# Layer-norm products and map scaling moved from GpSimd to VectorE, with five small moves in the order of the work

**Profiler page.** How to read it: one execution, slowest core, us unless ns; L and a number is a source line. 1 busy time by engine, 2 the same in 40 slices (tenths; PEclk the granted TensorE clock), 3 DMA queues, 4 the chain that set the end, 5 groups by cost and what they waited for, 6 DMA issues and landing times.

```text
span 208.3 us, 2771 instructions; the slowest of 8 cores (205.8 to 208.3 us)
## 1 busy us (share of the span) xinstructions
PE 190.6 (91%) x1038; PEld 160.3 (77%) x1038; DVE 171.9 (83%) x165; ACT 153.3 (74%) x186; POOL 27.6 (13%) x25
## 2 busy tenths in 40 slices
PE   8879999899699899999899999997999799999940
PEld 7879999898488687768687878765888688888830
DVE  0668889997599699699999878599999979699930
ACT  3679976665589676979797999967765795777550
POOL 1000203000493000004001000550400000000020
PEclk9999999999999999999999999999999999999996
DMA  6999999999999999999999999999999999995007
GB/s 124 278 346 339 328 311 341 321 284 236 335 340 330 348 341 340 346 335 337 359 337 340 329 346 302 329 327 335 351 329 315 330 341 324 333 333 200 9 0 201
DMA packets 13567, 62.64 MB, mean 301 GB/s; under 512 B 1729, under 2 KB 2033, under 8 KB 9073
## 3 DMA queue, kind: packets, MB, share of 16 engines
q1 hardware_dynamic: 13264, 62.40, 91.9%
q10 hardware_dynamic: 194, 0.05, 0.1%
q0 software_dynamic: 96, 0.02, 0.0%
HBM read 61.40 MB, written 1.06 MB: 300 GB/s over the span
## 4 chain that ended last, share of the span: by engine, by line
DMA 30%; DVE 22%; PE 18%; ACT 14%; issue 8%; SPq 5%; ACTq 0%; DVEq 0%
DMA w_raw<-w_dram 30%; DVE w_lo L601 15%; ACT w_hi L390 8%; PE quad L854 6%; PE quad L859 6%; PE quad L855 6%; SPq L269 3%; ACT logits L434 1%; DVE mix_b L711 1%; DVE x_square L607 1%; SPq L263 1%; ACT L480 1%; ACT L461 1%; ACT L434 1%; DVE mix_lo L727 1%
## 5 line engine op out<-in xcount | busy, mean ns | idle before, releaser
L601 DVE TENSOR_TENSOR w_lo<-w_raw,w_hi 128x1024 fp32r<-128x1024 f32 (+2 forms) x81 | 136.1, 1706 | 21.0 <-ACT w_hi L390 20.6
L390 ACT ACTIVATE w_hi<-w_raw 128x1024 fp32r<-128x1024 f32 (+2 forms) x81 | 111.3, 1386 | 36.3 <-DMA w_raw<-w_dram 35.6
L854 PE MATMUL rest<-w_hi,x_split 128*128 128x512 f32 x128 | 51.2, 400 | 0.3 <-ACT w_hi L390 0.3
L855 PE MATMUL rest<-w_hi,x_split 128*128 128x512 f32 x128 | 50.0, 391 | 0.0
L859 PE MATMUL rest<-w_lo,x_split 128*128 128x512 f32 x128 | 36.3, 395 | 2.1 <-DVE w_lo L601 2.1
L859 PEld LDWEIGHTS rest<-w_lo,x_split 128*128 128x128 f32 x128 | 23.6, 188 | 9.0 <-DVE w_lo L601 4.2
L854 PEld LDWEIGHTS rest<-w_hi,x_split 128*128 128x128 f32 x128 | 24.0, 188 | 6.0 <-ACT w_hi L390 0.7
L855 PEld LDWEIGHTS rest<-w_hi,x_split 128*128 128x128 f32 x128 | 24.1, 188 | 4.7
L854 PE MATMUL quad<-w_hi,mix_hi 128*128 128x512 f32 x64 | 25.2, 394 | 0.0
L855 PE MATMUL quad<-w_hi,mix_lo 128*128 128x512 f32 x64 | 24.9, 389 | 0.0
L859 PE MATMUL quad<-w_lo,mix_hi 128*128 128x512 f32 x64 | 18.3, 390 | 0.0
(11 more groups left out here) (135 smaller groups left out, 162.8 us busy)
## 6 DMA issues: line engine op xcount, KB each, us to landing
w_raw<-w_dram SPq DMA_DIRECT2D x35, 1024.0 KB, 13.6
w_raw<-w_dram SPq DMA_DIRECT2D x38, 512.0 KB, 16.8
w_raw<-w_dram SPq DMA_DIRECT2D x8, 256.0 KB, 9.2
x_raw<-x_t_dram SPq DMA_DIRECT2D x3, 384.0 KB, 9.5
out_dram<-y SPq DMA_DIRECT2D x4, 256.0 KB, 3.9
bias_raw<-rel_table SPq DMA_DIRECT2D x2, 256.0 KB, 18.6
maps_sb<-maps_dram SPq DMA_DIRECT2D x1, 512.0 KB, 15.6
x_raw<-x_t_dram SPq DMA_DIRECT2D x2, 192.0 KB, 4.7
```

The costliest lines, as they stand in the source:

```text
L390: sc.activation(w_hi[n % SPLIT_SLOTS][:, at], w_raw[n % RAW_SLOTS][:, at], ACT.Copy).then_inc(hi_done, 1)
L601: ve.tensor_tensor(w_lo[n % SPLIT_SLOTS][:, at], w_raw[n % RAW_SLOTS][:, at], w_hi[n % SPLIT_SLOTS][:, at].bitcast(F32), ALU.subtract).the ...
L854: pe.matmul(bank, high(kt), hi, start=kt == 0 and not begun, stop=False)
L855: pe.matmul(bank, low(kt), hi, start=False, stop=False)
```

**Old kernel.**

- measured time: 211.66 us, median of 3 (211.66 to 212.55)
- profiled execution: 210.11 us; span of its slowest core 208.3 us
- spans of the cores: 205.8 to 208.3 us, granted TensorE clock 0.977 to 0.995
- busy share of the span: TensorE 91%, VectorE 83%, ScalarE 74%, GpSimd 13%
- memory traffic: 62.64 MB, 301 GB/s on average
- TensorE busy, 110 to 140 us: 30.0 of 30 us
- TensorE busy, 139 to 145 and 158 to 164 us: 4.74 of 6 and 4.84 of 6 us
- VectorE busy, 139 to 164 us: 24.94 of 25 us
- GpSimd, the two layer-norm products: 2.69 us from 132.48 and 3.22 us from 135.25
- GpSimd, spread of the final norm's row: 2.59 us from 147.08
- TensorE, turn of mix_b: 1.04 us from 146.69
- TensorE, first matmul of step 43: at 164.62 us, 0.23 us for one and 12 in a step

**Reference program.**

```python
h = _rmsnorm(x, norm_g[l])
proj = jnp.einsum('bsd,de->bse', h, w_in[l])            # 2048 -> 5120 columns
ua, va, ga, q, k, v, gb, xc, gc = jnp.split(proj, pts, axis=-1)
# ya: gelu(ua) * (w_s @ layernorm(gelu(va)) + b_s), per block of 128 tokens
ya = _spatial_gating(ua, va, a_ln_g[l], a_ln_b[l], a_w_s[l], a_b_s[l])
# yb: attention over the own and the previous chunk of 64, with sinks and a bias table
yb = _swa_sink_attention(q, k, v, b_sinks[l], rel_bias)
# yc: (trailing means over 2/4/8/16 tokens - token) @ w_pool * scale
yc = _multiscale_pool(xc, c_w_pool[l], c_scale[l])
mix = jnp.concatenate([ya * silu(ga), yb * silu(gb), yc * silu(gc)], axis=-1)
x = x + jnp.einsum('bse,ed->bsd', mix, w_out[l])        # 2048 -> 2048
return _rmsnorm(x, final_g)
```

**Modification.** The two products of the layer norm (by gain and by shift) leave GpSimd and run on VectorE at J = 33. The scaling of the pooling map by `c_scale` leaves GpSimd for VectorE at J = 27. GpSimd, which did them ahead of the spread of the final norm's row, now spreads that row as soon as the row is loaded. The two products of the attention output with its gate move on VectorE from J = 33 and 35 to J = 35 and 36. The sum of the two parts of xc moves from J = 9 to J = 8. The copies of the turned mix quarters to high and low parts (ScalarE and VectorE) move one J later, from 37 and 42 to 38 and 43, while TensorE turns them where it did. ScalarE does an extra tiny Exp at J = 10, after the square roots of J = 9.

```diff
--- before.py
+++ after.py
@@ -81,6 +81,7 @@
 AT_KV = 4
 AT_SSQ = 8
 AT_ROOTS = 9
+AT_WARM_EXP = 10
 AT_V_TURN = 13
 SCORES_AT = (15, 18, 21, 24)
 
@@ -93,7 +94,8 @@
 AT_SGU = 37
 AT_SILU = (AT_LN + 1, AT_LN + 2, last_step("ga") + 1, last_step("gc") + 1)
 AT_MIX = (AT_SILU[2] + 3, AT_SILU[3] + 1)
-AT_MIX_B = (33, 35)
+AT_MIX_B = (35, 36)
+AT_MAP_SCALE = 27
 AT_POOLED = (14, 15, 17, 18, 20, 21, 23)
 AT_POOL_MAP = 39
 AT_MIX_TURN = (37, 37, 42, 42)
@@ -351,18 +353,10 @@
             pool.wait_ge(late_loaded, 16)
             pool.memset(w_s_sb[CHUNK:P, :, 0:CHUNK], 0.0).then_inc(consts_set, 1)
             pool.wait_ge(consts_set, 4)
-            pool_rows = w_pool_sb.rearrange("p g d -> p (g d)")
-            pool.tensor_tensor(pool_rows, pool_rows, c_scale_sb, ALU.mult).then_inc(map_scaled, 1)
-            pool.wait_ge(map_scaled, 1)
 
             pool.wait_ge(scores_read, PIECES)
             final_row = final_g_sb[:].rearrange("p c d -> p (c d)")
             pool.dma_start(final_row[0:1, :], final_g).then_inc(final_g_loaded, 16)
-
-            pool.wait_ge(ln_shifted, 1)
-            settle(pool.tensor_tensor(va[:], va[:], ln_g_sb, ALU.mult))
-            pool.tensor_tensor(va[:], va[:], ln_b_sb, ALU.add).then_inc(ln_done, 1)
-            pool.wait_ge(ln_done, 1)
 
             pool.wait_ge(final_g_loaded, 16)
             pool.partition_broadcast(final_row, final_row[0:1, :]).then_inc(final_g_ready, 1)
@@ -527,6 +521,8 @@
                     square_tokens(3)
                 if J == AT_ROOTS:
                     token_roots()
+                if J == AT_WARM_EXP:
+                    sc.activation(warm[:], ones[:, 0:4], ACT.Exp).then_inc(act_warm, 1)
                 if J == AT_KV:
                     kv_low()
                 if J == AT_V_TURN + 1:
@@ -558,7 +554,7 @@
                 if J == last_step("xc") + 1:
                     xc_low()
                 for i, name in enumerate(("gb0", "gb1", "ga", "gc")):
-                    if J == AT_MIX_TURN[i]:
+                    if J == AT_MIX_TURN[i] + 1:
                         mix_high(i)
                     if J == AT_SILU[i]:
                         silu(i, name)
@@ -671,6 +667,18 @@
                 settle(ve.reciprocal(rstd_ln[:], root_ln[:]))
                 ve.scalar_tensor_tensor(out=shift_ln[:], in0=mean_var[:, 0:1], scalar=-1.0, in1=rstd_ln[:],
                                         op0=ALU.mult, op1=ALU.mult).then_inc(ln_inv, 1)
+
+            def layer_scale():
+                ve.wait_ge(ln_shifted, 1)
+                ve.wait_ge(broadcast_done, 1)
+                settle(ve.tensor_tensor(va[:], va[:], ln_g_sb, ALU.mult))
+                ve.tensor_tensor(va[:], va[:], ln_b_sb, ALU.add).then_inc(ln_done, 1)
+
+            def scale_map():
+                ve.wait_ge(late_loaded, 16)
+                ve.wait_ge(broadcast_done, 1)
+                pool_rows = w_pool_sb.rearrange("p g d -> p (g d)")
+                ve.tensor_tensor(pool_rows, pool_rows, c_scale_sb, ALU.mult).then_inc(map_scaled, 1)
 
             def gate_sgu():
                 ve.wait_ge(sgu_made, 1)
@@ -757,7 +765,7 @@
                     token_norms()
                 if J == AT_KV + 1:
                     sum_kv()
-                if J == last_step("xc") + 2:
+                if J == last_step("xc") + 1:
                     sum_xc()
                 if J == AT_ROOTS + 1:
                     row_norms()
@@ -776,6 +784,10 @@
                     layer_stats()
                 if J == AT_LN + 1:
                     layer_inv()
+                if J == AT_LN + 3:
+                    layer_scale()
+                if J == AT_MAP_SCALE:
+                    scale_map()
                 if J == AT_SGU + 1:
                     gate_sgu()
                 for i in range(2):
```

**After the run.** Change in run time: +1.5%.

| | before | after |
|---|---|---|
| median of 4 runs each | 211.94 us (211.66 to 212.55) | 215.25 us (214.32 to 215.64) |
| ratio, 95% interval | | 1.0146 [1.0105, 1.0187] |
| profiled execution, span of its slowest core | 210.11, 208.3 us | 215.24, 213.4 us |
| spans of the cores | 205.8 to 208.3 us | 208.4 to 213.4 us |
| TensorE, VectorE, GpSimd busy | 190.6, 171.9, 27.6 us | 191.3, 172.5, 20.9 us |

What follows compares the result with a forecast made beforehand. TensorE was taken to set the end, with VectorE setting its only gaps (2.5 us) and loads pacing the kernel earlier than 110 us. +0.8 us at step 44 less some 0.5 us gave +0.2 us: 211.8 us, range 209.9 to 213.2.

Steps and rivals of the forecast that it cites:

- the later copy of a and c: Ahead of step 44: VectorE ready at 168.1 us, TensorE wanting it near 166.4; before, the step could start at 167.3.
- the sooner spread of the final row: Two low parts on VectorE take 4.56 us instead of 6.46 beside the spread, 1.9 us saved.
- The second mix_b behind one more low part: After step 37: mix_b, behind 2.28 us more, ready near 147.8 us; TensorE's wait eats the first gap's gain.
- The two products on VectorE: VectorE pays back 2 x 0.69 = 1.4 us for the layer norm's products; its net is 1.6 us less.
- mix_b beside no GpSimd product: On VectorE, mix_b takes 0.69 us instead of 1.77 without GpSimd's product running, 1.1 us saved.
- The sooner xc sum: Earlier than 110 us: the sum one J sooner gains nothing, swallowed by waits for weights.
- The wait for mix_c: TensorE's 1.2 us gap between 140 and 170 us; mix_c ready some 1 us sooner, turned about 0.9 us sooner.
- the early Exp: Earlier than 110 us: taking the table load off the first softmax is swallowed by waits for weights.
- the early moves: The moves ahead of 110 us may still save some 0.5 us of the total.
- +0.8 us at step 44: Sum of the gains and later places: step 44 comes 0.8 us later, then TensorE runs without a gap.

**Why the prediction was wrong.**

The forecast was 211.8 us, +0.2 us on 211.66 (range 209.9 to 213.2). The kernel took 215.25 us, 3.3 us more than the 211.94 before.

**The main cause: the turned mix quarters are copied one J too late.** J counts the slots of the loop in which ScalarE and VectorE each split the weights of one step, so one J later is behind one more split. With that edit alone on the kernel before, the time rose from 210.28 to 215.32 us (ratio 1.0246). With that edit alone taken out of the changed kernel, the time was 210.22 us (ratio 1.0007 [0.9986, 1.0028]). TensorE works in the order of its program, and at two places it now comes ahead of the mix_lo (the low part of a turned quarter) that it needs: the pooling map behind step 39 and the first matmul of step 44. In the changed kernel it waits there 0.6 to 1.6 us on all cores, and 0.2 to 1.5 us on seven; with the copies back it waits at neither.

**The term that was missing: the wait at the map product.** The forecast had the price of the later copy of a and c at step 44 (1.7 us by its sum; 1.0 us in the median of the cores, 1.5 us at most), but none for the copies of the first two quarters, b0 and b1. This is the step that failed: it said nothing of the map product, which stands just ahead of step 40 and waits for both of them. From the second mix_b to the copies VectorE has in the changed kernel the second mix_b (0.69), two low parts (2.29 each), 0.50 us of waiting for a late load's high part, and the gating of `ua` (1.12). Both copies were done 1.2 us after TensorE was ready on core 6 (0.6 to 1.6 us over the cores).

**The term taken as free: the sooner spread of the final row.** The forecast counted as saved the 1.9 us by which GpSimd's spread of the row stretched two low parts. That was read on one core, core 2; before, the stretch was 0.8 us on six of the other seven. It was moved, not saved: beside the spread at 126 us two low parts took 5.63 us on core 6 instead of 4.49, the stretch was 1.1 to 1.6 us over the cores, and TensorE waited 0.9 us for the low part of step 32 (median of the cores), where it had not waited before. With the late copies the old place was worse: with GpSimd's work given back, and so the spread back at 147 to 149 us, TensorE waited 2.6 us at the map on seven cores and 0.6 us on the eighth, where the spread stretched no low part. Whether the sooner place wins anything with the copies where they were is not shown against 147 us. With the spread held back to 139 us, in an order without the later copies and mix_b products, the ratio was 1.0122 against 0.9969.

**What was right.** The second mix_b behind one more low part makes TensorE wait at its turn: 0.9 us on every core, and taking that back too brought the time from 210.22 to 209.54 us. The two products on VectorE take 0.69 us each, and mix_b beside no GpSimd product takes 0.69 instead of 1.77. The added work on VectorE does not make the kernel slower: with all of it kept and only the copies put back the ratio was 1.0007, and with it given back to GpSimd and the late copies kept the ratio was 1.0219, higher than 1.0146. The sooner xc sum was swallowed, as forecast: TensorE's wait for it ahead of step 11 (1.6 to 3.4 us on four cores, none on the others) went, and waits for weights (medians 0.8 and 0.7 us) appeared in steps 12 and 13. The wait for mix_c went too, but the 1.2 us that the forecast took from core 2 stood on two cores only; on the other six the turn and step 43 became 0.3 us shorter.

**Too little for the early Exp.** The forecast let the early moves save 0.5 us in all. In the changed kernel TensorE regains 1.3 us between steps 20 and 22, the length of the table load of 1.28 us that used to stand ahead of the first softmax. In all five other kernels with the early Exp it gains 1.2 to 1.3 us there; with the late copies alone on the kernel before, without the Exp, it gains nothing. With the late copies and mix_b products taken out, 1.1 us of this is still there at step 31. In the result it is hidden by the larger waits behind it. The Exp was not run alone, so its share in the 0.3% that this order wins is not shown.

**The sum.** The forecast's +0.8 us at step 44 less 0.5 us for the early moves, an amount for which it gave no row, stands against, by the steps' ends on all cores, +0.9 us at step 31, +1.2 at step 32, -0.5 to step 37, +1.1 at the turn of mix_b, +1.1 at the map, -0.4 to step 43 (mix_c no longer waited for) and +1.4 at step 44, 4.8 us in all. The +0.9 us ahead of step 31 did not appear in other runs with the same early order (-0.5 to -1.2 us), so it is taken here as spread between executions, which is not shown; with -0.5 to -1.2 us in its place 2.7 to 3.4 us are left, beside the 3.3 us of the runs.

**The waits do not add up.** In the changed kernel with only the copies of b0 and b1 put back, the wait at the map vanished and the one at step 44 grew, to 2.0 us on the slowest core, whose clock then fell; the ratio stayed at 1.0147 [1.0123, 1.0171]. Putting back the first pair alone does not help, putting back both pairs takes the whole loss away; the second pair alone was not put back.

**What to carry to other kernels.**

Before moving an operation later in an in-order engine, list every place that waits for its result, the small ones between the big steps too, and add up what now stands ahead of it: here one J later meant one more split of 2.3 us, and a split that itself waits for a load. Look at idle time too: before, the copy of a and c stood ahead of a stretch in which VectorE was idle anyway, now it stands behind such a stretch (1.03 us) and comes that much later. A broadcast on GpSimd has a price set by what VectorE does beside it: beside the splits at 126 us it made TensorE wait 0.9 us, at 139 us the wait was 3.1 us and the clock fell as well, and beside the gating and the copies, whose first input stands in PSUM, it held nothing up. Before counting a row as a gain, read it on the other cores too: two of the rows here (1.9 us and 1.2 us) were those of one or two cores.

**What the hardware did that was not expected.**

- A wait of TensorE can cost more than its length. With the later copies alone on the kernel before, seven cores had a gap of 3.1 us; on six of them the granted clock then fell to 0.50 (1.2 GHz) for 3.4 or 6.8 us, and a 128x512 matmul took 0.63 instead of 0.39 us. Against the seventh, whose clock stayed, 3.4 us of low clock cost about 1.6 us and 6.8 us cost 2.8 us, beside the 3.1 us of waiting. Gaps of 2.6 us (GpSimd's work given back) brought it on four cores of seven, and those four lost 1.6 us against the other three; gaps of 2.0 and 2.1 us (only the copies of b0 and b1 put back) on one core of two. In the changed kernel, with gaps of at most 1.6 us behind step 31, it came on no core. The Trainium skill, page "TensorE: Matmul & The Clock Gate", section "What's actually happening", says that the gate is set by how busy the engine has been recently; the rows here agree, as the clock fell only behind gaps.
- GpSimd's spread of a row does not slow VectorE's subtraction a little, it holds it up. In the run where it was held back the spread runs from 138.72 to 141.26 us, and the subtraction that began at 139.01 ends at 143.26, 2.0 us behind it, where alone it takes 2.29. On 62 of the 64 cores of the eight profiles the last low part beside the spread ends 2.0 us behind it (worked out from the traces). The Trainium skill, page "SBUF — State Buffer", section "SBUF: two separate sides", states that the port pair shared by VectorE (with two inputs in SBUF) and GpSimd is an exclusive lock and that the loser is blocked. That fits these numbers: 4.25 us is close to 2.25 us until the spread ends and then 2.0 us of work.
- It goes the other way as well. In the changed kernel on core 6 the spread began at 126.25 while a subtraction ran until 128.37, and ended at 130.54, 2.17 us behind it, so that it took 4.29 us, where alone it takes 2.30. On every core where a low part was running when the spread began, it ended 2.17 us behind that low part. The two cores left out above are those where the spread went on beside the gating of `ua` and the copies, whose first input stands in PSUM: these took 0.34 us and 0.68 us each, as without a spread, and nothing was held up.
